# Attention weights scaled by VectorE instead of GpSimd

## The edit

The scaling of an item's weights moves from GpSimd's list into VectorE's `att_rec`, right behind the reciprocal; VectorE waits for its own reciprocal (`step`) before it. The instruction, its operands and its semaphore for TensorE stay the same; the semaphore from VectorE to GpSimd goes.

```diff
@@ GpSimd @@
-            pool.wait_ge(s_gts, 1)
-            for n, (j, k, e) in enumerate(items):
-                if k is None:
-                    continue
-                kind, i, _, nb = span_of(k)
-                u, col = unit_at(n), 3 * (2 * j + e) + 2 - kind
-                pool.wait_ge(s_rec, u + 1)
-                nc.gpsimd.tensor_scalar(pbuf[u % 3][:, 0:nb * P], pbuf[u % 3][:, 0:nb * P], rec[:, u % 4:u % 4 + 1],
-                                        gts[:, i, col:col + 1], ALU.mult, ALU.mult).then_inc(s_scaled, 1)
@@ VectorE, att_rec @@
-                u = unit_at(t)
+                j, k, e = items[t]
+                kind, i, _, nb = span_of(k)
+                u, col = unit_at(t), 3 * (2 * j + e) + 2 - kind
                 dve.wait_ge(s_exp, t + 1)
-                nc.vector.reciprocal(rec[:, u % 4:u % 4 + 1], rsum[:, u % 4:u % 4 + 1]).then_inc(s_rec, 1)
+
+                step(nc.vector.reciprocal(rec[:, u % 4:u % 4 + 1], rsum[:, u % 4:u % 4 + 1]))
+                nc.vector.tensor_scalar(pbuf[u % 3][:, 0:nb * P], pbuf[u % 3][:, 0:nb * P], rec[:, u % 4:u % 4 + 1],
+                                        gts[:, i, col:col + 1], ALU.mult, ALU.mult).then_inc(s_scaled, 1)
```

More of the change, by code:

```diff
@@ L507, in build @@
             sem(n) for n in ("kv_ps", "kvT", "w_cmp", "cmp_weighted", "cmp_ps", "cmpT", "gates"))
-        s_S, s_max, s_exp, s_rec, s_scaled, s_cscaled, s_pv, s_comb = (
-            sem(n) for n in ("att_S", "att_max", "att_exp", "att_sum_inv", "att_scaled", "att_cmp_scaled", "att_pv", "att_O_taken"))
+        s_S, s_max, s_exp, s_scaled, s_cscaled, s_pv, s_comb = (
+            sem(n) for n in ("att_S", "att_max", "att_exp", "att_scaled", "att_cmp_scaled", "att_pv", "att_O_taken"))
         s_pt, s_ev = [sem("pt_A"), sem("pt_B")], [sem("ev_A"), sem("ev_B")]
```

## The program it belongs to

```python
p_c = masked_softmax(einsum(qg, kc), valid_c)          # 32 compressed keys
o_c = einsum(p_c, vc)
p_s = masked_softmax(einsum(qg, ks), kpos <= q_pos)    # selected blocks
o_s = einsum(p_s, vs)
p_w = masked_softmax(einsum(qg, k_win), valid_w)       # window
o_w = einsum(p_w, v_win)
out = g[..., 0:1] * o_c + g[..., 1:2] * o_s + g[..., 2:3] * o_w
```

## Where the time went without the edit

| | before |
|---|---|
| time, median of 3 runs (lowest to highest) | 2099.19 us (2095.49 to 2103.11) |
| the profiled execution's own time; its span | 2100.17 us; 2098.1 us |
| busy share of the span: PE, PEld, DVE, ACT, POOL | 96%, 76%, 39%, 25%, 18% |
| chain that ended last, by engine | PE 89%, DVE 3%, DMA 3%, ACT 2%, POOL 1% |
| L1025 (POOL, the scaling), all 128 | 100.4 us busy, mean 784 ns |
| L1188 (ACT, the exponential), all 128 | 89.8 us busy, mean 701 ns |

### One profiled run, no edit

The page is one execution under the profiler, slowest core; times in us unless marked ns, Lnnn a source line. Parts: engine busy times, 40 slices in busy tenths (PEclk is TensorE's granted clock), DMA queues, the critical chain, the costliest instruction groups (busy, mean ns, idle before and its releaser), DMA issues.

```text
span 2098.1 us, 28713 instructions
## 1 busy us (share of the span) xinstructions
PE 2018.0 (96%) x11391; PEld 1602.0 (76%) x11391; DVE 821.1 (39%) x1533; ACT 515.4 (25%) x938; POOL 370.3 (18%) x440
## 2 busy tenths in 40 slices
PE   5999999989999998999999999899999999999998
PEld 2588877776666665666676676899999999988876
DVE  2444333475556666632202257411111111235354
ACT  2322200134344444110200046311111111123232
POOL 0000111212222223222000043000000000155542
PEclk8999999999999999999989999999999999999999
DMA  9352001032000000454324354112112112235463
GB/s 347 124 180 101 21 21 42 1 89 81 11 11 11 11 11 11 144 156 137 98 81 111 110 177 156 61 43 59 41 41 61 41 41 61 88 123 162 149 191 111
DMA packets 172045, 184.38 MB, mean 88 GB/s; under 512 B 9893, under 2 KB 142221, under 8 KB 171470
## 3 DMA queue, kind: packets, MB, share of 16 engines
q1 hardware_dynamic: 171918, 182.59, 27.9%
HBM read 170.22 MB, written 16.53 MB: 89 GB/s over the span
## 4 chain that ended last, share of the span: by engine, by line
PE 89%; DVE 3%; DMA 3%; ACT 2%; SPq 1%; issue 1%; POOL 1%; ACTq 0%; POOLq 0%; DVEq 0%
PE ps L2674 23%; PE ps L2575 11%; PE ps L2178 8%; PE ps L2445 5%; PE ps L2199 5%; PE ps L2617 5%; PE ps L2619 5%; PE ps L2618 5%; PE ps L2396 3%; PE ps L2435 3%; PE ps L2413 3%; PE ps L2138 1%; DMA mnormB<-in_mlstm_norm_w 1%; DMA arena<-in_w_ada 1%; PE ps L2509 1%
## 5 line engine op out<-in xcount | busy, mean ns | idle before, releaser
L2674 PE MATMUL ps<-h_hi,wup_hi 128*128 128x344 f32 x1056 | 338.9, 321 | 7.2 <-DVE wup_lo L2030 3.3
L2674 PE MATMUL ps<-h_lo,wup_hi 128*128 128x344 f32 x1056 | 339.6, 322 | 0.0
L2674 PE MATMUL ps<-h_hi,wup_lo 128*128 128x344 f32 x1056 | 339.3, 321 | 0.0
L2674 PEld LDWEIGHTS ps<-h_hi,wup_hi 128*128 128x128 f32 x1056 | 199.8, 189 | 8.0 <-issue 4.4
L1056 POOL CAST ra_hi<-arena 128x384 fp32r<-128x384 f32 (+1 forms) x90 | 50.5, 561 | 861.1 <-PE ps L2674 465.8
L2674 PEld LDWEIGHTS ps<-h_lo,wup_hi 128*128 128x128 f32 x1056 | 199.5, 189 | 0.0
L2674 PEld LDWEIGHTS ps<-h_hi,wup_lo 128*128 128x128 f32 x1056 | 199.4, 189 | 0.0
L2178 PE MATMUL ps<-arena,hT 128*128 128x261 f32 (+2 forms) x768 | 194.2, 407 | 3.4 <-ACT hT L1111 2.5
L2617 PE MATMUL ps<-rw_hi,ra_hi 128*128 128x512 f32 x480 | 191.0, 398 | 5.2 <-DVE rw_lo L1888 5.2
L2619 PE MATMUL ps<-rw_lo,ra_hi 128*128 128x512 f32 x480 | 188.7, 393 | 0.0
L2618 PE MATMUL ps<-rw_hi,ra_lo 128*128 128x512 f32 x480 | 188.3, 392 | 0.0
(11 more groups left out here) (420 smaller groups left out, 2871.6 us busy)
## 6 DMA issues: line engine op xcount, KB each, us to landing
hT<-in_w_down SPq DMA_DIRECT2D x65, 512.0 KB, 3.4
arena<-in_w_ada SPq DMA_DIRECT2D x12, 2048.0 KB, 8.1
arena<-in_w_up SPq DMA_DIRECT2D x44, 512.0 KB, 4.7
arena<-in_w_out SPq DMA_DIRECT2D x24, 512.0 KB, 4.1
arena<-in_w_in SPq DMA_DIRECT2D x17, 512.0 KB, 4.5
arena<-in_cache_cmp_kv SPq DMA_DIRECT2D x64, 128.0 KB, 2.1
arena<-in_cache_slc_kv SPq DMA_DIRECT2D x128, 64.0 KB, 1.9
arena<-in_w_in SPq DMA_DIRECT2D x4, 1544.0 KB, 13.4
```

What stands on the lines that cost most here:

```text
L2674: ins = nc.tensor.matmul(ps[:, bank, 0:TG], w[:, k0 + k, :], h[:, k, toks], start=(k == 0 and j == 0), stop=(k == KD - 1 and j == 2))
```

## Timing with the edit

Run time went up by 0.69%.

| | before | after |
|---|---|---|
| time, median of 6 runs (lowest to highest) | 2094.68 us (2093.29 to 2103.11) | 2113.21 us (2106.70 to 2115.36) |
| ratio to before, 95% interval | | 1.0069 (1.0047 to 1.0091), some 14.5 us slower |
| the profiled execution's own time; its span | 2100.17 us; 2098.1 us | 2106.70 us; 2104.6 us |
| chain that ended last: PE, DVE, "issue", ACT | 89%, 3%, 1%, 2% | 85%, 6%, 3%, 2% |

The two medians lie 18.5 us apart; the ratio with its interval, from the same runs, gives some 14.5 us (9.8 to 19.1), and the text goes by it. Beside the experiments further down, the kernel before had medians of 2098.5 to 2099.2 us, from which 2113.2 us is 14 us away.

The account below looks back on a forecast made before the run. TensorE was taken to bound most of the attention, the VectorE-ScalarE ring the last stretch. With +5 us there and +2 us at the longest items of the filled stretches, it forecast 2106 us, range 2096 to 2118 us.

Parts of the forecast that it names:

- this ring: VectorE and ScalarE: exponential, reciprocal, next item's maximum, next exponential; turn from 2.17 to about 2.8 us at 640 keys.
- The last stretch: Last sixteen attention items, gate matmuls used up: about 3.2 instead of 2.86 us per item, or +5 us.
- The filled stretches: Attention where gate matmuls keep TensorE busy 19.52 of 20 us: longer ring mostly hidden, +2 us at the longest items.
- The term of 2 us: Added for the longest items of each pair of heads, where the longer ring shows in the filled stretches.
- The shorter branch: Weights' way to the transposes: 0.88 us of GpSimd and hand-over against 0.65 us, a third of a microsecond saved per item.
- The way to a faster kernel: Last stretch: GpSimd's branch, not the ring, holds TensorE; about 2092 us; faster by over 0.3% had chance 0.12.
- GpSimd's branch: The weights' way through GpSimd's scaling to TensorE's transposes, 0.88 us of GpSimd at 640 keys, beside the ring.

## Looking back

### Why the prediction was right, and where its sum was off

**The main cause.** The change made the kernel slower by 0.69%, some 14.5 us, because VectorE's scaling stands between one item's reciprocal and the next item's maximum, in a ring in which ScalarE's next exponential waits for that maximum. With an operation of about the same length (a maximum over an unused place) put there in the kernel before, and GpSimd still scaling the weights and no slower for it, the kernel took 2113.01 us (ratio to before 1.0086, interval 1.0056 to 1.0116), against 2113.21 us for the changed kernel; a second scaling put behind the next maximum instead cost nothing (2100.07 us, ratio to before 1.0007 with the interval 0.9993 to 1.0022). The prediction named this ring, and its turn at 640 keys: about 2.8 us forecast, 2.83 us in the trace, 2.17 before. The direction (slower) and the range (2096 to 2118 us) held; of the size it had half, since it added 7 us where some 14.5 came.

**The last stretch: sized right.** The prediction put +5 us on the last sixteen items of the attention, where the gate matmuls have run out: about 3.2 instead of 2.86 us per item. By the exponentials' start times they took 42.3 us before and 47.8 after, 2.8 and 3.2 us per item. Some of the 47.8 comes from 3.4 us in which TensorE ran at 1.2 GHz (granted clock 0.91 in 820 to 840 us); with the other operation in the ring and no such dip it was 46.7 us, +4.4.

**The filled stretches: the term that failed.** The prediction said that the longer ring "stays mostly under what TensorE needs there; it shows only at the longest items of each pair of heads, for which I add 2 us". These stretches, in which the gate matmuls fill TensorE's gaps, grew by 8.5 us (253.7 to 262.2); in the third pair of heads every query block from the second to the seventh took 0.1 to 0.7 us more, and the last, with the longest items, nothing. The term of 2 us was too small by 6.5, and the step that failed is that the ring was compared with TensorE's own need and with nothing else: the exponential of the ring is also what ScalarE has to finish before the tanh that empties the PSUM bank of the gate matmuls. TensorE's waits for that tanh grew from 2.4 to 12.8 us. With the tanh moved ahead of the exponential, and nothing else, the changed kernel took 2100.56 instead of 2113.21 us, and its filled stretches 250.8 us, within 0.4 us of the kernel before with that order (250.4 us). (The order helps the kernel before too, 253.7 to 250.4 us and some 5 us in all, but less.) So the comparison of ring and TensorE was right by itself; it was the work queued behind the ring that was missed. Adding 8.5 and 5.5 us gives 14 us of the 15.4 us by which the attention grew in the two traces; the prediction's 2 and 5 gave 7.

**The shorter branch.** The prediction gave the branch to the transposes a third of a microsecond per item and said that this can hardly help; it did not: TensorE waited 12.5 us for the scaled weights after, 10.3 before.

**The way to a faster kernel.** The prediction's strongest counter-case was that GpSimd's branch, not the ring, held TensorE in the last stretch, with about 2092 us if it did. Half of it was true, against the prediction's own sentence that the ring counts there: with the scaling left out altogether, which takes it out of the branch and of the ring, the last stretch took 37.5 us instead of 42.3 and the kernel 2094.19 us (ratio 0.9976), so the branch had held it. But the change took the scaling off GpSimd by putting it into the ring, and the stretch then took longer, 47.8 us. A place for it outside both was not tried.

**What is left open.** With the tanh ahead of the exponential in both, the change still costs a factor of 1.0036, about 7.6 us. In the two traces, in which the attention differs by 10.4 us, 7.0 lie in the last stretch (49.3 against 42.3 us), where TensorE's granted clock was 0.83 in 20 us of the changed kernel, and 3.1 at the starts of the pairs of heads, where its clock was lower too (0.76 against 0.91 in 20 us); how much of it is the clock was not isolated.

### What to carry to other kernels

Before work is moved onto an engine with idle time, find the ring that its list takes part in: here 60 us more of VectorE's busy time cost some 14.5 us at a place that another engine waits for, and a second scaling of nearly the same size behind that place cost nothing that could be measured. Then look at what stands behind the delayed instruction in the other engine's list: an unrelated operation that is ready (here a tanh that frees a PSUM bank) is held up with it, and an engine that has nothing to do with the change then waits. Putting such a ready operation ahead of the one that waits made the changed kernel some 11.5 us faster and the kernel before some 5 us.

### What the runs showed of the hardware

While VectorE scaled 640 columns of fp32 from SBUF to SBUF, GpSimd's scaling of 640 columns took 1157 ns instead of 878, and VectorE's took 595 ns, no more than the 604 ns that it took behind the maximum, where it hardly ever overlapped with GpSimd's. A reduction of 436 columns of SBUF by VectorE, of about the same length (587 ns) and in the same place, left GpSimd at 874 ns. One such pair in the run of the kernel before with a second scaling by VectorE behind the reciprocal (timeline):

```profile
821.31 0.60 DVE L1741 TENSOR_SCALAR arena<-arena,rstd 128x640 f32<-128x640 f32 x1
821.50 1.16 POOL L1026 TENSOR_SCALAR arena<-arena 128x640 f32<-128x640 f32 x1 [1.67 <-DVE arena L1740]
```

They overlap for 821.91 - 821.50 = 0.41 us, and GpSimd becomes 0.28 us longer. At 128 columns the two overlap for 0.14 us on the mean, and GpSimd takes 462 ns, where it took 447 beside the reduction: it loses some 0.13 us less than the overlap at either size.

```profile
L1026 POOL TENSOR_SCALAR arena<-arena 128x128 f32<-128x128 f32 x16 | 7.4, 462 | 71.2 <-DVE arena L1740 71.2
```

The Trainium skill ("SBUF — State Buffer", section "Who interferes with whom") says that a VectorE operation in a two-port mode, as `tensor_scalar` can be, shares a pair of SBUF ports with GpSimd and the one that comes second is blocked until the first ends, and that a reduction does not contend. The traces agree on which of the two slows GpSimd down, and show it losing 0.28 of the 0.41 us.
